# Two decoder blocks in one launch: new order of work around a retention core and a latent attention

**Profile.** The page is one execution under the profiler, slowest core; times in us unless marked ns, Lnnn a source line. Parts: engine busy times, 40 slices in busy tenths (PEclk is TensorE's granted clock), DMA queues, the critical chain, the costliest instruction groups (busy, mean ns, idle before and its releaser), DMA issues.

```text
span 1540.7 us, 27632 instructions
## 1 busy us (share of the span) xinstructions
PE 1386.6 (90%) x11864; PEld 1168.6 (76%) x11864; DVE 719.4 (47%) x1207; ACT 527.4 (34%) x815; POOL 211.2 (14%) x180
## 2 busy tenths in 40 slices
PE   6999899996777777686999989999999999999997
PEld 6998568764344444344978979999999876899997
DVE  5365665421111121113865664565456564565644
ACT  6346553110000010013334454434435434544342
POOL 4132002200000000000100023211234200111132
PEclk9999999799888798779999999999999999999999
DMA  9341218989999999999635142444454321445340
GB/s 355 139 159 54 85 56 349 393 374 428 428 429 428 428 427 429 428 428 424 238 125 208 66 178 110 163 166 150 148 199 174 141 106 60 159 176 208 126 176 28
DMA packets 32856, 360.05 MB, mean 234 GB/s; under 512 B 5376, under 2 KB 8448, under 8 KB 10752
## 3 DMA queue, kind: packets, MB, share of 16 engines
q1 hardware_dynamic: 32768, 358.76, 58.0%
HBM read 357.70 MB, written 1.05 MB: 233 GB/s over the span
## 4 chain that ended last, share of the span: by engine, by line
PE 70%; DMA 18%; DVE 3%; ACT 3%; issue 2%; SPq 1%; POOL 1%; DVEq 0%; ACTq 0%; POOLq 0%
PE PS L550 42%; DMA expert_w<-in_w 16%; PE PS L563 5%; PE PS L1013 4%; PE PS L603 3%; PE PS L1034 2%; DMA raw_x<-in_ret_qk 2%; PE PS L977 1%; SPq L400 1%; PE PS L1104 1%; PE PS L851 1%; PE PS L1189 1%; ACT wh L1443 1%; PE PS L587 1%; PE PS L579 1%
## 5 line engine op out<-in xcount | busy, mean ns | idle before, releaser
L1961 DVE TENSOR_TENSOR wl<-raw,wh 128x4096 fp32r<-128x4096 f32 (+2 forms) x66 | 267.6, 4054 | 206.8 <-ACT wh L1443 206.7
L1443 ACT ACTIVATE wh<-raw 128x4096 fp32r<-128x4096 f32 (+2 forms) x66 | 219.5, 3326 | 113.8 <-PE PS L550 108.4
L550 PE MATMUL PS<-UH,wh 128*128 128x272 f32 (+1 forms) x840 | 244.5, 291 | 11.9 <-DVE wl L2017 11.6
L550 PE MATMUL PS<-UH,wl 128*128 128x272 f32 (+1 forms) x840 | 241.4, 287 | 0.0
L550 PE MATMUL PS<-UL,wh 128*128 128x272 f32 (+1 forms) x840 | 240.9, 287 | 0.0
L1013 PE MATMUL PS<-expert_w,XW 128*32 128x256 f32 x2048 | 156.5, 461 | 86.7 <-DMA expert_w<-in_w 86.4
L1013 PEld LDWEIGHTS PS<-expert_w,XW 128*32 128x32 f32 x2048 | 70.8, 128 | 161.0 <-DMA expert_w<-in_w 106.9
L550 PEld LDWEIGHTS PS<-UH,wh 128*128 128x128 f32 x840 | 158.9, 189 | 12.9 <-DVE wl L2017 11.6
L550 PEld LDWEIGHTS PS<-UL,wh 128*128 128x128 f32 x840 | 159.3, 190 | 0.4
L550 PEld LDWEIGHTS PS<-UH,wl 128*128 128x128 f32 x840 | 159.1, 189 | 0.0
L2326 DVE TENSOR_TENSOR SG<-PS,SG 128x128 f32<-128x128 f32 x32 | 9.3, 292 | 270.0 <-ACT SG L1712 269.9
(11 more groups left out here) (526 smaller groups left out, 3025.7 us busy)
## 6 DMA issues: line engine op xcount, KB each, us to landing
expert_w<-in_w SPq DMA_DIRECT2D x96, 2048.0 KB, 20.4
raw<-in_up SPq DMA_DIRECT2D x22, 2048.0 KB, 8.2
raw<-in_down SPq DMA_DIRECT2D x16, 1408.0 KB, 6.1
raw<-in_ret_v SPq DMA_DIRECT2D x4, 2048.0 KB, 8.5
raw<-in_ret_gate SPq DMA_DIRECT2D x4, 2048.0 KB, 8.2
raw<-in_ret_o SPq DMA_DIRECT2D x4, 2048.0 KB, 8.6
raw<-in_ret_qk SPq DMA_DIRECT2D x3, 2048.0 KB, 12.9
raw<-in_w_in_ga SPq DMA_DIRECT2D x2, 2048.0 KB, 8.2
```

Source lines behind the costliest of these rows:

```text
L550: mm = pe.matmul(gbank(g)[:, c0:T], w[:, c:c + P], x(k)[:, c0:], start=(k == 0 and j == 0), stop=(k == nk - 1 and j == 2))
L1443: act.activation(WH[n % 2][:, 0:w], raw(n)[:, 0:w], ACT.Copy).then_inc(hi_done, 1)
L1961: dve.tensor_tensor(wl_of(n)[:, 0:w], raw(n)[:, 0:w], WH[n % 2][:, 0:w].bitcast(F32), ALU.subtract).then_inc(lo_done, 1)
```

**Timings so far.**

| | before |
|---|---|
| median of 3 runs (lowest to highest) | 1541.97 us (1540.78 to 1544.36) |
| the profiled execution: its own time | 1542.55 us |
| its span in the profile | 1540.7 us |
| TensorE busy | 1386.6 us (90%) |
| VectorE busy | 719.4 us (47%) |
| ScalarE busy | 527.4 us (34%) |
| GpSimd busy | 211.2 us (14%) |
| chain that ended last: TensorE, DMA, VectorE, ScalarE, GpSimd | 70%, 18%, 3%, 3%, 1% |
| mean granted TensorE clock | 0.946 of full speed |

**Reference program.**

```python
# layer 0: retention, 4 heads, 272 tokens in chunks of 64
sc = jnp.einsum('bhid,bhjd->bhij', qc, kc) * intra       # scores times decay
o  = einsum(sc, vc) + (terms of the earlier chunks)
on = ((of - mu) * lax.rsqrt(var + GN_EPS)) * gn_g        # per head, over its 512 values
h  = h + (jax.nn.silu(gate) * on) @ w_o
h  = h + (jax.nn.silu(hn @ w1) * (hn @ w3)) @ w2
# layer 1: latent attention, 8 heads, keys and values from a 512-wide latent
kv_a = rmsnorm_2(h, norm_kv_g) @ w_kv_a
c_kv = rmsnorm_2(kv_a[..., :512], kv_a_norm_g);  k_rope = apply_rope(kv_a[..., 512:], cos, sin)
kv = (c_kv @ w_kv_b).reshape(B, L, 8, 256)
cq = rmsnorm_2(hn @ w_q_a, q_a_norm_g);  q = cq @ w_q_b  # its 64 rotary columns go through apply_rope
h = h + softmax(mask(q @ k.T * scale)) @ v @ w_o;  h = h + swiglu(h)
```

**Patch.** In the retention core the order of TensorE's work is changed, ScalarE takes the root of a head before it reads the next, waits for remainders one by one, and takes a first root (its result is overwritten) while the gates run; two slab splits are cut in quarters, and one quarter comes later. The first decay moves ahead of the last gate. In `products_as_split` with four units the fourth unit's first four blocks stand behind those of the others, and each unit waits for its own bank. The last layer's keys go unit by unit, and their slab's split is cut in quarters. The rotations change their banks, the fourth comes behind the first maximum, and scores wait for the rotations of their own head.

```diff
@@ products_as_split, TensorE
-                for u in range(count):
-                    bank_free(g + u)
-                for k in range(nk):
-                    before(k)
-                    if parts is not None: ... wait for both parts of block k
-                    for u in range(count): ... three matmuls
+                order = [(k, u) for k in range(nk) for u in range(count)]
+                if count == 4:
+                    order.sort(key=lambda ku: (ku[0] >= 4, ku[0] < 4 and ku[1] == 3))
+                for k, u in order:
+                    if k == 0:
+                        bank_free(g + u)
+                    if u == 0:
+                        before(k)
+                        if parts is not None: ... wait for both parts of block k
+                    ... three matmuls
@@ retention core, TensorE
-            def ret_values(h):
+            def ret_values(h, units=range(4)):
...
             ret_scores(1)
             ret_values(0)
             ret_scores(2)
+            ret_squares(0)
             ret_values(1)
-            ret_squares(0)
             ret_scores(3)
+            ret_squares(1)
             ret_values(2)
-            ret_squares(1)
-            ret_values(3)
+            ret_values(3, range(0, 2))
             ret_squares(2)
-            ret_out(0, 8)
+            ret_values(3, range(2, 4))
+            ret_out(0, 2)
             ret_squares(3)
-            ret_out(8, 12)
-            ret_out(12, 16)
+            ret_out(2, 16)
@@ last layer, TensorE
-            products_as_split(UNIT0["kn"], 4, n, 4, *CK, None, 0,
-                              lambda k: pe.wait_ge(freed["dve"], FREED[UNIT0["kvc"] + k][1]))
+            pe.wait_ge(freed["dve"], FREED[UNIT0["kvc"] + 3][1])
+            for u in range(4):
+                product(UNIT0["kn"] + u, n, 4 * u, 4, *CK)
...
-                if j >= 4:
-                    pe.wait_ge(rot_free, 10 + j - 3)
-                pe.matmul(sbank(j % 4)[:, c0:T], rot[:], t, start=True, stop=True).then_inc(rot_mm, 1)
+                if j == 2:
+                    pe.wait_ge(rot_free, 11)
+                pe.matmul(sbank(j - 1 if j else 1)[:, c0:T], rot[:], t, start=True, stop=True).then_inc(rot_mm, 1)
...
-            pe.wait_ge(rot_done, 15)
@@ mla_scores
                 if t == 0:
+                    pe.wait_ge(rot_done, 10 + 2 + h // 2)
                     pe.wait_ge(freed["dve"], max(FREED[UNIT0[f"qn{h}"]][1], FREED[ready[f"kn{h}"]][1]))
+                elif h == 0:
+                    pe.wait_ge(rot_free, 13)
@@ mla_turned
-                if i >= 2:
+                if i < 2:
+                    pe.wait_ge(rot_free, 14 + i)
+                else:
                     pe.wait_ge(at_ca, base + i - 1)
@@ retention core, ScalarE
-                hi(n + 2 * RH + s + 2)
+                if s == 3:
+                    c = GAINS["eps_heads"]
+                    root_mean(RCOL[:, 0:1], gains[:, c:c + 1], RV, "eps_heads")
+                    for q in range(4):
+                        hi_part(n + 2 * RH + 5, q)
+                else:
+                    hi(n + 2 * RH + s + 2)
             def ret_read(h):
                 if h >= 2:
-                    act.wait_ge(rlo_done, 4 * (h - 1))
                     act.wait_ge(gr_done, h - 1)
                 for v in range(4):
+                    if h >= 2:
+                        act.wait_ge(rlo_done, 4 * (h - 2) + v + 1)
...
             for h in range(RH):
+                act.wait_ge(gv_mm, h + 1)
+                root_mean(GRS[:], sbank(3)[:, 0:T], RV, "eps_heads").then_inc(gstd, 1)
                 if h + 1 < RH:
                     ret_read(h + 1)
-                act.wait_ge(gv_mm, h + 1)
-                root_mean(GRS[:], sbank(3)[:, 0:T], RV, "eps_heads").then_inc(gstd, 1)
@@ last layer, ScalarE (VectorE's remainders, lo for hi, in the same way)
-            for u in range(3):
+            for u in range(2):
                 latent(UNIT0["krq"] + 1 + u, u, CQH, "qa", late)
-            hi(FIRST_SLAB["kv_a"])
+            hi_part(FIRST_SLAB["kv_a"], 0)
+            latent(UNIT0["krq"] + 3, 2, CQH, "qa", late)
+            for q in range(1, 4):
+                hi_part(FIRST_SLAB["kv_a"], q)
@@ retention core, VectorE
-            dve.wait_ge(unit_done, UNIT0["gate"] + 16)
-            weigh(0)
             for s in range(4):
                 for u in range(4):
                     j = 4 * s + u
                     g = UNIT0["gate"] + j
                     dve.wait_ge(unit_done, g + 1)
+                    if j == 15:
+                        weigh(0)
                     freeing(dve.tensor_tensor(GATE[:, j, :], gbank(g)[:, 0:T], rs[:], ALU.mult))
...
-            lo(n + 2 * RH + 5)
+            for q in range(3):
+                lo_part(n + 2 * RH + 5, q)
             for h in range(RH):
                 if h + 2 < RH:
                     weigh(h + 2)
+                if h == 1:
+                    lo_part(n + 2 * RH + 5, 3)
@@ last layer, VectorE
-            for j in range(2):
-                rotated(11 + j, QR[:, j, META:], ROT_M, META)
+            rotated(11, QR[:, 0, META:], ROT_M, META)
             scaled_out(UNIT0["qn0"], QN[:, 0, late], RQS, late)
-            for j in range(2, 4):
+            for j in range(1, 3):
                 rotated(11 + j, QR[:, j, META:], ROT_M, META)
             scaled_out(UNIT0["qn1"], QN[:, 1, late], RQS, late)
-            lo_part(FIRST_SLAB["kv_b"], 0)
...
             mla_maxima(0)
+            rotated(14, QR[:, 3, META:], ROT_M, META)
+            lo_part(FIRST_SLAB["kv_b"], 0)
```

More of the change, by code:

```diff
@@ L590, in products_as_split @@
             def products_as_split(g, count, n, nk, xh, xl, parts, c0=0, before=lambda k: None):
-                for u in range(count):
-                    bank_free(g + u)
                 wh, wl = WH[n % 2], wl_of(n)
-                for k in range(nk):
-                    before(k)
[L597 to L606, removed]
+                order = [(k, u) for k in range(nk) for u in range(count)]
[6 more added lines that the diff above has]
+                        before(k)
+                        if parts is not None:
+                            pe.wait_ge(nhi_done, parts[0] + k + 1)
+                            pe.wait_ge(nlo_done, parts[1] + k + 1)
+                    c = (u * nk + k) * P
+                    for j, (w, x) in enumerate(((wh, xh), (wh, xl), (wl, xh))):
+                        mm = pe.matmul(gbank(g + u)[:, c0:T], w[:, c:c + P], x(k)[:, c0:],
+                                       start=(k == 0 and j == 0), stop=(k == nk - 1 and j == 2))
+                    if k == nk - 1:
+                        mm.then_inc(unit_done, 1)
             def total(count, acc, bank, c0=0):
@@ L1192, in ret_out @@
                             mm.then_inc(unit_done, 1)
-            def ret_values(h):
+            def ret_values(h, units=range(4)):
                 pe.wait_ge(st_done, 3 * (h + 1))
-                for v in range(4):
+                for v in units:
                     g = UNIT0["ro"] + 4 * h + v
@@ L2033, in _ @@
             link(dve.tensor_tensor(sinw[:], sinw[:], rs[:], ALU.mult))
+            ROT_BANKS = (1, 0, 1, 2, 3)
             def rotated(j, t, scratch, c0=0):
@@ L2039, in rotated @@
                 dve.wait_ge(rot_mm, j + 1)
-                dve.tensor_tensor(scratch[j % 2][:, c0:], sbank((j if j < 10 else j - 10) % 4)[:, c0:T], sinw[:, c0:],
+                dve.tensor_tensor(scratch[j % 2][:, c0:], sbank(j % 4 if j < 10 else ROT_BANKS[j - 10])[:, c0:T], sinw[:, c0:],
                                   ALU.mult).then_inc(rot_free, 1)
@@ L2437, in silu @@
                                          in1=GSIG[j % 2][:], op0=ALU.mult, op1=ALU.mult).then_inc(gate_t, 1)
[L2439 to L2448, removed]
             def weigh(h):
@@ L2461, in weigh @@
                         .then_inc(st_done, 1)
-            dve.wait_ge(unit_done, UNIT0["gate"] + 16)
-            weigh(0)
+            for s in range(4):
+                for u in range(4):
+                    j = 4 * s + u
+                    g = UNIT0["gate"] + j
+                    dve.wait_ge(unit_done, g + 1)
+                    if j == 15:
+                        weigh(0)
+                    freeing(dve.tensor_tensor(GATE[:, j, :], gbank(g)[:, 0:T], rs[:], ALU.mult))
+                    if j:
+                        silu(j - 1)
+                if s < 3:
+                    lo(n + 2 * RH + s + 2)
             silu(15)
@@ L2555, in _ @@
             lo(n + 2)
-            for u in range(3):
+            for u in range(2):
                 latent(UNIT0["krq"] + 1 + u, u, CQH, CQL, "qa", late, 44 + u + 1)
-            lo(FIRST_SLAB["kv_a"])
+            lo_part(FIRST_SLAB["kv_a"], 0)
+            latent(UNIT0["krq"] + 3, 2, CQH, CQL, "qa", late, 44 + 3)
+            for q in range(1, 4):
+                lo_part(FIRST_SLAB["kv_a"], q)
             for u in range(3):
```

**Effect.** Run time went down by 1.2%.

| | before | with the change |
|---|---|---|
| median (lowest to highest), 4 runs each | 1542.03 us (1540.78 to 1544.36) | 1522.68 us (1520.93 to 1525.58) |
| ratio to before, 95% interval | 1 | 0.9880 (0.9866 to 0.9894) |
| the profiled execution: its own time, its span | 1542.55, 1540.7 us | 1525.58, 1523.8 us |
| TensorE busy | 1386.6 us | 1377.7 us |

A forecast was written before the change was run, and what follows sets the result against it. TensorE was taken to bound the kernel where the change acts. Terms: 5.8 + 2 + 2.2 + 2.4 + 1.6 + 2 - 1 = 15.0 us, so 1541.97 - 15 = 1527 us, range 1521 to 1535 in 8 cases of 10.

The forecast's parts named there:

- Main cause: Where the change acts, TensorE bounds the kernel; its idle time there can be won, and no arithmetic is removed.
- no new wait stood behind the core: Behind each changed place TensorE is the only limit, so the gain should reach the kernel's end.
- The mechanism in the core: Retention core: a serial loop per head from root to GpSimd's four remainders, then ScalarE's readings; reordering overlaps two heads' chains.
- The core's size: Retention core: 5.8 us of TensorE waits gone, about 2 us more from small gaps and lower-clock matmuls.
- two waits: Retention core: TensorE idles 4.4 us for ScalarE's readings and 1.4 us for the last split; both should go, 5.8 us.
- small gaps and the clock: Retention core: about 2 us, an estimate, from small gaps and matmuls at a lower clock after the long pause.
- Split products and keys: Split products no longer wait at their start for the last bank, 2.2 us; last layer's keys begin with first free bank, 2.4.
- waits behind the two residuals: Split products: two waits behind the residual go, 2.2 us, as the fourth unit hides the split before it is needed.
- Rotations and scores: Last layer: scores wait for one rotation instead of five, 1.6 us; held clock about 2; later rotation may cost 1.
- VectorE's later rotation: Ahead of the scores: the later rotation delays VectorE's next step, which may take back 1 us.
- The step that doesn't hold as it was put: At the scores: if TensorE doesn't pause there, the clock should hold and give about 2 us.

**Why the prediction held, and where its terms were off.**

The forecast was 1527 us, 15.0 us less; 1522.68 were measured, 19.4 less, inside the range.

**Main cause, right.** Most of the gain is TensorE's idle time: its waits in the second half of the kernel fell from 17.6 to 4.4 us, which is 13.2 of the 18.7 us that this half is shorter in the traces. The largest part is the retention core (from the last gate slab to the end of the first output slab), in the trace 63.9 us before and 55.1 with the change. The change to the core alone made the kernel 0.9928 of before (0.9908 to 0.9949), everything else alone 0.9942 (0.9927 to 0.9957); the sum of the two agrees with the whole, 0.9880. As forecast, no new wait stood behind the core.

**The mechanism in the core, right.** The prediction named a serial loop in which ScalarE reads the next head only behind GpSimd's four remainders of this one, and takes the root only behind the reading; a turn of it took 9.9 us. With the root put back behind the readings, the core took 57.6 us; with TensorE's old order put back, 59.7. Each order is part of it: the early root needs early squares. With the root put back a turn still took only 8.1 us, as each reading waited for its own remainder and not for all four; the prediction named this part too, but no run undoes it alone, nor the first root taken early or the split in quarters. The trace agrees with what the Trainium skill (PSUM — Partial Sum Buffer, section "Engine vs sequencer instructions") says of ScalarE, VectorE and GpSimd, that their queues are strictly first in, first out: before, ScalarE stood idle 2.66 us for GpSimd ahead of a reading while the root waited in program order behind it.

**The core's size, slightly low.** Forecast 5.8 us for two waits and 2 for small gaps and the clock, measured 8.8: 7.0 of idle time, as the core had two more waits of 1.4 and 0.7 us, and about 1.5 for the clock, which had stood at 0.50 for 2.9 us.

**Split products and keys, right in sum.** The products that run while their activations are still being split were to lose their waits behind the two residuals, 2.2 us, and the last layer's keys theirs, 2.4; measured 1.1 + 1.0 and 2.7. A third such product, behind the first feed-forward layer, was left out of the forecast. It lost its wait of 0.8 us for the last bank, but gave only 0.3 us: TensorE now waits 0.9 us instead of 0.4 behind it, for a remainder that stands on VectorE behind the next slab's split (ScalarE 3.53, VectorE 4.42 us, both in the chain that ended last).

**Rotations and scores, the mis-sized term.** Forecast 1.6 for the wait + 2 for the clock - 1 for VectorE's later rotation = 2.6 us; in the traces it was 4.9. The 1 us was not taken back: TensorE is busy through the whole stretch. The clock was worth 3.4 us there in the two traces compared, as it stood at 0.62 for 8.9 us before; the next paragraph says why that is no firm figure.

**The step that doesn't hold as it was put** is that the clock falls because TensorE pauses at the scores. With that pause filled by matmuls nobody reads, the stretch took 15.5 instead of 18.6 us, but the kernel's time stayed at 1.0002 (0.9992 to 1.0012): in that trace the clock fell behind other pauses, which come earlier. In another, with only the retention core changed, the same pause of 1.59 us was followed by full clock. So a fall there is no fixed cost of the pause. With all longer pauses filled the trace had full clock and was 4.2 us shorter from the last gate slab on, while the time stayed at 1.0007 (0.9993 to 1.0020); that kernel also had dummy matmuls on the path of the first block, which cost it some 1.7 to 3.7 us by the traces, so it doesn't settle the matter. The clock's share in the gain stays open: 13.2 us are idle time by the trace, the measured gain is 16.3 to 20.7 us, about 5 us are clock in the two traces compared, and no timing of a kernel changed for the clock alone shows them.

**What to carry to other kernels.**

On engines that run in program order, put the short step that opens another engine's long chain (here a root of 0.5 us) ahead of the long steps that don't feed it, and move the work that feeds that step forward as well; one without the other gave back 2.5 to 4.6 us of 8.8 here. Let a reader wait for the piece that it needs and not for the last one: the loop's turn was 8.1 us instead of 9.9 with that. A term read from a lower clock in one trace is less certain than a wait: check that the fall comes at the same place in a second trace before it is put in the sum. And where dummy work is added through a shared helper, look in the trace for every place where it lands.

**What the hardware showed.**

TensorE's granted clock had two levels here, full (2.4 GHz) and half (0.50, 1.2 GHz). Behind a wait of 4.4 us it stood at 0.50 for 2.9 us of dense matmuls and then rose; behind the 4.5 us wait of another run, whose code is the same up to there, it stayed low for longer (0.51 over 6 us, then 0.92). A fall came behind this wait in all three traces that have it unfilled. A wait of 2.4 us had a fall behind it in one run (0.72 over 6 us) and none in another (1.00 throughout), one of 1.6 us likewise (0.62 over 8.9 us, and 1.00). That matmuls bring it back agrees with the Trainium skill (TensorE: Matmul & The Clock Gate, "What's actually happening"): the default state is throttled, and activity releases it. What I had not expected is that the same code loses the time at different places from run to run.
